# Causal attention on one core: the PSUM banks shared out as two for scores and four for turned exponents, in place of three and three

## The edit

Scores and projections get two banks (0 and 1), turned exponents four (2 to 5). The instructions, their order on each engine and what they read are the same; only the bank that each result goes to, and the earlier name whose eviction PE waits for, differ.

```diff
-    NS, NTB = 3, 3
+    NS, NTB = 2, 4
     GROUP = 4
     NPT = 2 * GROUP
-    SC0, TB0, OB0 = 0, 3, 6
+    SC0, TB0, OB0 = 0, 2, 6
```

## The computation

```python
def _causal_attention(q, k, v):            # (b, s, h, 96), (b, s, h, 96), (b, s, h, 64)
    ...
    def one_block(args):                   # 128 queries at a time
        qi, i = args
        sc = jnp.einsum('bqhd,bkhd->bhqk', qi, k).astype(jnp.float32) * scale
        mask = kpos[None, :] <= qpos[:, None]
        sc = jnp.where(mask[None, None], sc, -jnp.inf)
        p = jax.nn.softmax(sc, axis=-1).astype(v.dtype)
        return jnp.einsum('bhqk,bkhd->bqhd', p, v)
```

## Where the time went without the edit

| | |
|---|---|
| median of three runs | 4029.23 us |
| time of the profiled execution | 4030.66 us |
| its span, from the first to the last instruction | 4028.9 us |
| PE busy over the span | 3772.0 us (94%) |
| DVE busy over the span | 2214.4 us (55%) |
| ACT busy over the span | 1204.6 us (30%) |
| score matmuls, L3245 (640 passes) | 248.6 us, 540 ns each |
| turning, L3260, of the large tiles (800) | 103.3 us, 281 ns each |
| eviction of scores by DVE, L3365, large tiles | 125.9 us in 208 instructions |

### One profiled run, no edit

One profiled execution on the slowest core, in us unless ns is written; L12 is line 12 of the kernel. 1 busy time (PEld: TensorE's weight loads), 2 busy tenths in 40 slices (PEclk: granted clock), 3 DMA queues, 4 the chain that ended last, 5 costly groups with the idle time before them and its releaser, 6 DMA issues. The chain is left out here.

```text
span 4028.9 us, 48826 instructions
## 1 busy us (share of the span) xinstructions
PE 3772.0 (94%) x18971; PEld 1980.1 (49%) x18971; DVE 2214.4 (55%) x3725; ACT 1204.6 (30%) x2355; POOL 727.5 (18%) x660
## 2 busy tenths in 40 slices
PE   6999899999799989999999989899998999999898
PEld 3444354444577764444444434343554355565543
DVE  7688426653466655222225877622456466565578
ACT  3333123454355547301110001111222244444300
POOL 0000000000566650022113332223110000000032
PEclk8999999999899999999999999999998999999999
DMA  5122673567645544222324633321101100000133
GB/s 189 47 50 49 112 150 112 112 123 127 172 158 175 180 140 141 82 73 84 125 84 146 230 105 120 118 96 68 48 32 37 35 1 8 8 1 6 58 125 110
DMA packets 590152, 386.33 MB, mean 96 GB/s; under 512 B 412019, under 2 KB 525783, under 8 KB 586979
## 3 DMA queue, kind: packets, MB, share of 16 engines
q1 hardware_dynamic: 573059, 315.57, 28.4%
q0 software_dynamic: 10336, 42.47, 2.9%
q10 hardware_dynamic: 6528, 25.17, 1.6%
HBM read 252.59 MB, written 130.55 MB: 95 GB/s over the span
## 5 line engine op out<-in xcount | busy, mean ns | idle before, releaser
L632 PE MATMUL bank<-uT,front_W 128*128 128x512 f32 (+1 forms) x1216 | 489.3, 564 | 4.4 <-ACT front_b_ L839 4.4
L564 PE MATMUL bank<-uT,front_W 128*128 128x512 f32 (+1 forms) x896 | 363.5, 564 | 0.0
L632 PEld LDWEIGHTS bank<-uT,front_W 128*128 128x128 f32 x1216 | 232.7, 192 | 252.6 <-issue 246.0
L564 PEld LDWEIGHTS bank<-uT,front_W 128*128 128x128 f32 x896 | 170.0, 191 | 183.1 <-issue 179.8
L3245 PE MATMUL bank<-kT,attn_qT 96*128 96x512 f32 (+3 forms) x640 | 248.6, 540 | 7.6 <-ACT kT L3305 6.8
L1614 PE MATMUL bank<-uT 128*128 128x512 f32 x512 | 224.3, 596 | 4.3 <-PEq L1183 4.3
L3245 PEld LDWEIGHTS bank<-kT,attn_qT 96*128 96x128 f32 x640 | 114.1, 190 | 131.2 <-issue 74.7
L1313 POOL TENSOR_TENSOR scan_U<-scan_U,gla_w 128x512 f32<-128x512 f32 x144 | 146.9, 1041 | 168.8 <-DVE scan_U L1501 168.8
L3365 DVE TENSOR_SCALAR_CACHE_REDUCE attn_sc_big<-bank 128x512 f32<-128x512 f32 (+1 forms) x208 | 125.9, 627 | 72.9 <-PE bank L3245 71.0
L1614 PEld LDWEIGHTS bank<-uT 128*128 128x128 f32 x512 | 96.5, 191 | 119.8 <-issue 119.8
L1303 POOL TENSOR_TENSOR scan_SP<-scan_S,eGl 128x512 f32<-128x512 f32 x144 | 146.9, 1041 | 19.9 <-DVE scan_S L1520 13.6
(11 more groups left out here) (547 smaller groups left out, 7070.8 us busy)
## 6 DMA issues: line engine op xcount, KB each, us to landing
scan_gq<-gla_asks_keys_values SPq DMA_DIRECT2D x36, 768.0 KB, 7.7
scan_dq<-delta_qkv SPq DMA_DIRECT2D x32, 768.0 KB, 6.2
merge_gates<-merge_r ACTq DMA_DIRECT2D x16, 1024.0 KB
uT<-merge_gates SPq DMA_DIRECT2D x16, 1024.0 KB, 8.8
gla_asks_keys_values<-front_a SPq DMA_DIRECT2D x14, 1152.0 KB, 11.0
front_W<-in_w_in SPq DMA_DIRECT2D x28, 512.0 KB, 10.7
delta_qkv<-front_b_ SPq DMA_DIRECT2D x8, 1152.0 KB, 9.9
gla_asks_keys_values<-front_b_ SPq DMA_DIRECT2D x8, 1152.0 KB, 17.8
```

The source lines that it names most:

```text
L564: m = pe.matmul(bank[:, conv_bank(f, b), 0:n], W[:, f % 2, k, :], uT[:, k, t0:t0 + n], start=(k == 0), stop=(k == KT - 1))
L632: mm = pe.matmul(bank[:, b, 0:n], W[:, s, k, :], uT[:, k, t0:t0 + n], start=(k == 0), stop=(k == KT - 1))
```

## A guess before measuring

PE was taken as the engine that the others follow, waiting on DVE. Per pair, scores +11.2, projections +2.35, turned chunks -3.6 make 9.9 us, 39.6 for four: 4069 us forecast, range 4052 to 4087 (72%).

## Timing with the edit

New time over old: 1.0099, so slower.

| | before | after |
|---|---|---|
| median | 4029.55 us (4 runs) | 4069.8 us (4 runs, 4067.75 to 4071.12) |
| span of the profiled execution | 4028.9 us | 4068.4 us |
| from the start of P(2) to the start of P(3) on PE | 149.74 us | 159.43 us |
| from the start of the first projection to the start of the last share on PE | 604.1 us | 646.9 us |

The change makes the kernel slower: the ratio is 1.0099, 95% interval 1.0081 to 1.0116, which is 40 us against a forecast of 39.6. In a later group of runs the changed kernel took 4064.8 us against 4024.1, ratio 1.0100 (1.0083 to 1.0117).

The account below looks back on a forecast made before the run.

Parts of the forecast that it names:

- P: Projection step of a pair of heads: with two banks, scores start at 14.6 instead of 12.27 us, +2.35 a pair.
- S0 and R7: Scores with one piece a tile, then turning: DVE ends the scores as before, turning wins 0.5 us.
- S6 and R0: Scores with three full pieces and a short one a tile: 14.9 instead of 11.7 us; two-chunk turning wins nothing.
- The round trip of a bank: Score bank, release to release: 1.91 us against PE's 1.72 to fill two banks; about 0.2 wait each second piece.
- two banks are enough: Rival: DVE's 0.69 is shorter than PE's 0.86, so only the four turned banks count; 4016 us, chance 4%.
- The rival that the waits only move: PE leaves scores later but would have waited for DVE in turning anyway; only projections cost; 4026 us, chance 5%.
- S3's loss: Score step where DVE ends 1.0 us later; the turning step behind it wins 1.0 and pays for that.
- Short pieces: Score pieces of 128 or 256 keys ending a tile: the next tile waits for the other bank; tile 3.82 us.
- The two large terms: Per pair of heads: scores lose 11.2 us, and the fourth bank for turned chunks wins 3.6 back.
- The projections: Queries and keys alternate on two banks; a query bank's trip is 3.35 us a block, +2.35 us a pair.
- The clock: PE's granted clock: no loss taken; as a rival it falls in many new gaps, 4090 us and more, chance 8%.
- The forecast of what the profile would show: Profile after: three idle gaps of about 0.8 us before query blocks, tens of us idle before scores for DVE.

Follow-up runs that it names:

- e7: The changed kernel with a single bank for scores and projections, four for turned exponents, one bank unused; 4566.0 us in one run.
- e1: The changed kernel with turned exponents cut from four banks to three, one bank left unused; 4082.7 us, ratio 1.0145 to the kernel before.
- e6: The changed kernel with each score tile cut into pieces of about even width, as many as before; 4057.4 us, ratio 1.0083 to the kernel before.
- e3: The kernel before with all six banks in one ring, in filling order, for projections, scores and turned chunks; 3996.3 us, ratio 0.9926.

## Looking back

### Why the prediction was right

The sum held step by step; the lines are the steps from P(2) to P(3) of the two profiles, in us.

| step | forecast | measured |
|---|---|---|
| P | +2.35 | 14.40 - 12.26 = +2.14 |
| S7 and R3 | +1.4 | +2.07 - 0.61 = +1.46 |
| S0 and R7 | -0.5 | +0.91 - 1.46 = -0.55 |
| S6 and R0 | +3.1 | 14.92 - 11.72 = +3.20 |
| S1 and R6 | -0.5 | +0.77 - 1.28 = -0.51 |
| S5 and R1 | +1.6 | +1.62 - 0.04 = +1.58 |
| S2 and R5 | +0.85 | +1.84 - 1.00 = +0.84 |
| S4 and R2 | +1.65 | +2.21 - 0.78 = +1.43 |
| S3 and R4 | 0 | +1.25 - 1.18 = +0.07 |
| sum | +9.95 (9.9 in the prediction) | +9.7 |

- **The round trip of a bank** was the step that decided, and e7 measured it alone: 1.91 us, the number worked out from five parts read in the trace before. That is why "two banks are enough" fell: that an eviction is shorter than a matmul (0.69 against 0.86 us) is not the test; the whole trip, 1.91, against PE's time to fill both banks, 1.72, is.
- **The rival that the waits only move** held for two of the eight score steps. S0 and S1 cost nothing, because DVE bounds them. In the other six DVE's end moved too. S3's loss is no exception: in e1 it stays, with R4 at 10.64 us as before, so it is the fourth bank that pays for it in the changed kernel.
- **Short pieces** carry part of the loss in S6, S4 and S2, as e6 shows; most of S6's 3.2 us stays when they go, since the wide pieces' trips set the tile.
- **The two large terms** were both a little too small, and the total owes something to luck. e1 takes them apart: without the fourth bank a pair takes 14.14 us more than before, 2.14 of it in the projections, so the scores cost 12.0 us where 11.2 were forecast, and the fourth bank wins 4.45 back where 3.6 were. Each is off by some 0.8, and the two cancel. Part of it is how the loss was counted: in S2, S3 and S4 the prediction went by the end of DVE, and PE comes out 0.7 us later than that. The R steps that won more than forecast are R5 (1.0), R4 (1.18) and R2 (0.6).
- **The projections** were mis-sized by 0.2 us: a query bank's trip is 3.33 us for the first block and 3.27 for the next two, not 3.35. ACT starts its copy 2.02 us after the start of a later block (3524.82 - 3522.80), where the first block's 2.09 had been taken for all.
- **The clock** was put beside the sum at nothing, with an upper end. The granted clock over the phase was 0.98, above the 0.95 that would have told against the prediction, but it cost more than nothing: in the profile after, two falls of 2.8 us in S7 against one of 1.7 before. That this does not show in the total beyond the forecast is a coincidence of executions: attention takes 42.8 us longer in the profile after (38.9 of it from the steps, 3.9 from clock), but it began 5.8 us earlier, after phases that the change does not touch and in which the clock was at 1.2 GHz for 150 us instead of 164, and the output phase took 2.5 us longer.
- **The forecast of what the profile would show** was too high for the idle time in P, 0.43 to 0.49 us as recorded and not 0.8: query blocks start 3.27 us apart where PE needs 2.57, and the record counts only what lies behind the modelled end of the last pass. The prediction's 0.2 us of idle time before scores was one of three such rows, 0.6 in all, which changes nothing in its sum.

What stays open: e3 wins 8.6 us a pair by its steps, 34 in all, and its medians show 27. The interval of the ratio, 24 to 36 us, holds both. The two profiles differ by 34.6, but the profile of the kernel before is from an execution 7.4 us slower than the median that e3 is compared with, and no run here tells where in the program these 7.4 us lie.

### What to carry to other kernels

Before a PSUM bank is taken from a ring, add up the trip of one bank from release to release (wait, weight load, passes, reader's start, eviction) and compare it with PE's time to fill every bank that the ring has left; an eviction that is shorter than a matmul does not say that two banks are enough. Where the busy times of two rings alternate, one common ring in the order of filling is worth a trial: here the scores ran as fast as with three banks of their own, R3 turned its eight chunks without a stop, and it beat the five fixed splits that were run. A wait that the weight loads show and the matmuls don't is cover, which a smaller ring uses up.

### What the runs showed of the hardware that was not expected

With one score bank (e7) PE was busy for 3.94 of 6.80 us at the start of S(0, 6), at a granted clock of 1.00, which then went to 0.50 and stayed there for the rest of the step; the trip of a bank grew from 1.91 to 2.86 us. With two banks PE was busy for 13.38 of 14.91 us in S6 and the clock stayed at 1.00. So a bank too few cost its waits in the changed kernel's S6, and in e7, with longer waits, the clock too. The Trainium skill ("TensorE: Matmul & The Clock Gate", section "A second HAM failure mode: psum-queue depth-cycling") describes a kernel that cycles through PSUM banks and idles briefly between matmul groups so often that the clock goes up and down. The trace of e7 agrees, with the clock at 1.00 and then 0.50 in one step and at 0.68 in the mean of the phase; the trace of the changed kernel's S6, at 1.00 throughout, does not show it.
